# Moving the residual add of the final stage from VectorE to GpSimd, for seven of eight tiles

### Which function is being tuned?

```python
def rmsnorm(x, g):
    xf = x.astype(jnp.float32)
    y = xf * lax.rsqrt(jnp.mean(xf * xf, axis=-1, keepdims=True) + NORM_EPS)
    return (y * g.astype(jnp.float32)).astype(x.dtype)
...
    out = jnp.zeros((T, D), jnp.float32).at[tok_pad].add(y.astype(jnp.float32) * w_pad[:, None])
...
        h_lat = h_lat + g2 * hier_moe(modulate(rmsnorm(h_lat, norm_ffn[layer]), sh2, sc2), *moe_args)
...
    return rmsnorm(h_lat, norm_final)
```

### What was edited?

For tiles 0 to 6, GpSimd adds the residual to the scaled first rows, and VectorE then adds the weighted second rows with one multiply-add. For tile 7, ScalarE does no scaling and GpSimd no add: VectorE does both in a multiply-add on the first rows, followed by the one on the second rows.

```diff
         def a_final(e):
             for i in range(NL_T + 2):
-                if i < NL_T:
+                if i < NL_T - 1:
                     e.wait_ge(*y1_in[i].of(i))
                     e.activation(Yc[:, i, :], Yc[:, i, :], ACT.Copy, scale=w12[:, 0, i:i + 1]).then_inc(*acop.by("first", i))
...
+        def g_final(e):
+            for t in range(NL_T - 1):
+                e.wait_ge(*acop.of("first", t))
+                e.tensor_tensor(Yc[:, t, :], Yc[:, t, :], XO[:, t, :], ALU.add).then_inc(*gmul.by("final", t))
+
         def v_final(e):
             for i in range(NL_T + 2):
                 if i < NL_T:
                     y = Yc[:, i, :]
+                    if i < NL_T - 1:
+                        e.wait_ge(*gmul.of("final", i))
+                    else:
+                        e.wait_ge(*y1_in[i].of(i))
+                        vo.seq(e, e.scalar_tensor_tensor(y, y, w12[:, 0, i:i + 1], XO[:, i, :], ALU.mult, ALU.add))
                     e.wait_ge(*y2_in[i].of(i))
-                    e.wait_ge(*acop.of("first", i))
-                    vo.seq(e, e.scalar_tensor_tensor(y, OT[:, i, :], w12[:, 1, i:i + 1], y, ALU.mult, ALU.add))
-                    e.tensor_tensor(y, y, XO[:, i, :], ALU.add).then_inc(*vmul.by("final_x", i))
+                    e.scalar_tensor_tensor(y, OT[:, i, :], w12[:, 1, i:i + 1], y, ALU.mult, ALU.add).then_inc(*vmul.by("final_x", i))
...
             g_route(e)
             g_experts(e)
+            g_final(e)
```

### Where does the old version spend its time?

One profiled execution on the slowest core, in us unless ns is written; L12 is line 12 of the kernel. 1 busy time (PEld: TensorE's weight loads), 2 busy tenths in 40 slices (PEclk: granted clock), 3 DMA queues, 4 the chain that ended last, 5 costly groups with the idle time before them and its releaser, 6 DMA issues.

```text
span 3893.9 us, 51478 instructions
## 1 busy us (share of the span) xinstructions
PE 3696.6 (95%) x18568; PEld 2590.5 (67%) x18568; DVE 2136.4 (55%) x4141; ACT 1420.1 (36%) x3393; POOL 1167.3 (30%) x1212
## 2 busy tenths in 40 slices
PE   7999899999999999999999999999999999969995
PEld 4888466655788656655677776788888788833331
DVE  4877667345588666445365464444444444464445
ACT  3434556123233555224344443431333322221213
POOL 2255000033126000033043344455444355113331
PEclk9999999999999999999999999999999999979998
DMA  5001310022101232122101001102101211059997
GB/s 209 29 1 46 127 56 23 31 76 82 68 29 44 87 111 96 38 78 71 50 27 43 21 28 72 44 31 91 35 23 43 113 44 35 31 234 365 369 356 294
DMA packets 90871, 355.46 MB, mean 91 GB/s; under 512 B 21224, under 2 KB 53488, under 8 KB 71808
## 3 DMA queue, kind: packets, MB, share of 16 engines
q1 hardware_dynamic: 72192, 313.33, 21.5%
q0 software_dynamic: 18432, 38.85, 2.7%
HBM read 405.50 MB, written 42.02 MB: 115 GB/s over the span
## 4 chain that ended last, share of the span: by engine, by line
PE 75%; DVE 5%; issue 4%; ACT 2%; POOL 2%; DMA 1%; DVEq 0%; PEldq 0%; SPq 0%; PEld 0%; POOLq 0%; ACTq 0%
PE psum L351 20%; PE psum L96 8%; PE psum L90 8%; PE psum L2190 6%; PE psum L4401 6%; PE psum L1486 4%; PE psum L1515 4%; PE psum L4423 3%; PE psum L2908 2%; PE psum L2659 2%; PE psum L2663 2%; PE psum L2683 1%; PE psum L2865 1%; PE psum L509 1%; PE psum L2027 1%
## 5 line engine op out<-in xcount | busy, mean ns | idle before, releaser
L351 PE MATMUL psum<-arena 128*128 128x256 f32 x5264 | 1170.3, 381 | 23.4 <-ACT arena L364 8.3
L351 PEld LDWEIGHTS psum<-arena 128*128 128x128 f32 x5264 | 995.3, 191 | 169.9 <-issue 19.5
L96 PEld LDWEIGHTS psum<-arena 128*128 128x128 f32 (+1 forms) x2948 | 331.6, 142 | 201.3 <-issue 120.5
L96 PE MATMUL psum<-arena 128*128 128x128 f32 (+1 forms) x2948 | 427.7, 280 | 34.4 <-ACT arena L2997 6.0
L90 PE MATMUL psum<-arena 128*128 128x256 f32 (+3 forms) x1408 | 426.8, 457 | 7.3 <-DVEq L223 5.7
L90 PEld LDWEIGHTS psum<-arena 128*128 128x128 f32 x1408 | 263.0, 191 | 138.7 <-issue 90.4
L2190 PE MATMUL psum<-arena 128*128 128x512 f32 x576 | 260.7, 601 | 0.9 <-ACT arena L2314 0.9
L4401 PE MATMUL psum<-arena 128*64 x512 | 229.5, 602 | 4.9 <-issue 3.1
L4402 PE MATMUL psum<-arena 128*64 128x512 f32 x512 | 229.6, 602 | 0.0
L218 DVE SCALAR_TENSOR_TENSOR arena<-arena 128x256 f32<-128x256 f32 (+1 forms) x164 | 131.5, 807 | 135.1 <-ACT arena L215 134.7
L431 POOL TENSOR_TENSOR arena<-arena 128x512 f32<-128x512 f32 x75 | 102.3, 1363 | 333.6 <-PE psum L351 257.1
(11 more groups left out here) (431 smaller groups left out, 6245.8 us busy)
## 6 DMA issues: line engine op xcount, KB each, us to landing
arena<-w_gu SPq DMA_DIRECT2D x32, 2048.0 KB
arena<-w_ada SPq DMA_DIRECT2D x24, 2048.0 KB
arena<-w_dn SPq DMA_DIRECT2D x32, 1024.0 KB
arena<-w_in SPq DMA_DIRECT2D x12, 2048.0 KB
arena<-w_out SPq DMA_DIRECT2D x6, 2048.0 KB
arena<-gate_rows_scratch SPq DMA_DIRECT2D x36, 256.0 KB, 3.4
x_scratch<-arena SPq DMA_DIRECT2D x18, 512.0 KB, 2.8
arena<-x SPq DMA_DIRECT2D x16, 512.0 KB, 10.1
```

The costliest lines, as they stand in the source:

```text
L96: ins = e.transpose(o, i, idn)
L351: ins = e.matmul(P[f.banks[b]][:, 0:c], left[:, k, :], right[:, k, :], start=(k == 0 and i in (1, 4, 5, 6)), stop=(k == 3), skip_group_che ...
```

### What were the times without the change?

| | before |
|---|---|
| time, median of three runs | 3888.07 us (3886.71 to 3890.98) |
| span of the profiled execution | 3893.9 us |
| busy over the span | PE 95%, DVE 55%, ACT 36%, POOL 30% |
| busy from 3860 to 3894 us | PE 0, DVE 29.19 us, ACT 21.11 us, POOL 0 |
| DMA in that stretch | 85% busy, 340 GB/s |

### What was expected?

It took ScalarE's order to bound the last stage: tile 0's sum at 3864.6 us plus three 6.85 us loops put tile 6 at 3885.1, ending about 1.7 us later. It predicted 3889.7 us, range 3886.2 to 3894.5 us.

### Faster or slower?

The edit hardly moved the run time (+0.19%).

The changed kernel takes 3897.61 us (median of 13 runs, 3891.82 to 3907.55); the kernel before, in 13 runs beside it, 3889.11 us. The ratio is 1.0019, with a 95% interval of 1.0011 to 1.0027: slower by 7.4 us by the ratio (0.0019 x 3889.11) and by 8.5 us by the medians. The time lies above the predicted range.

What follows compares the result with a forecast made beforehand.

Steps and rivals of the forecast that it cites:

- predicted range: Time of the whole changed kernel: 3886.2 to 3894.5 us, around a forecast of 3889.7 us.
- within 0.2%: Outcome for the whole kernel: its time differs from the kernel before by at most 0.2%; chance 0.92.
- its sum: Last stage: tile 0's sum at 3864.6, three 6.85 us loops to 3885.1, then six unchanged VectorE instructions; end 1.7 us later.
- ScalarE's order: Last stage: ScalarE scales tile t+2 only after tile t's squares and root, closing a two-tile loop of about 6.85 us.
- three loops: Last stage: three loops of 6.85 us bring tile 6's sum to 3885.1 us, where it was ready at 3883.4.
- Tile 0's sum: Start of the last stage: ready about 1.25 us later through GpSimd's longer add, at 3864.6 instead of 3863.4 us.
- six VectorE instructions behind tile 6's sum: End of the last stage: VectorE runs six instructions after tile 6's sum, before as after the change.
- From the start of a tile's squares to ScalarE's next scaling: Term of the last stage's loop: squares to next scale take 1.62 us (3879.78 to 3881.40).
- strongest way to a slower kernel: Last stage: VectorE and GpSimd hold each other up, GpSimd's adds take 4.6 us each, kernel about 3898 us.
- slower by over 0.2%: Outcome for the whole kernel: over 0.2% slower than the kernel before; chance 0.06.
- four times 2.1 us: Slow case in the last stage: 4.6 us adds cost 2.1 us more each, for tile 0 and three loops.

### Why was the prediction wrong?

**What was measured.** No difference was forecast, 3889.7 us with a range of 3886.2 to 3894.5 us. The changed kernel took 3897.61 us, ratio 1.0019 (1.0011 to 1.0027). By the ratio that is just inside the outcome "within 0.2%", which had been given 0.92, and the interval reaches over that bound. This does not support the forecast: its sum had the last stage longer by 1.7 us, and the stage grew by 6.3 us.

**The main cause.** GpSimd's add, which reads SBUF, and a VectorE instruction with two inputs in SBUF do not run at the same time, so the add was not moved beside VectorE's work but in between it, and there it takes longer: about 2.2 us instead of VectorE's 1.22 us. From GpSimd's first add (3857.93 us) to the end of VectorE's last instruction (3894.05) the changed stage lasts 36.1 us, and this is nearly the sum of both engines, seven adds of 2.2 us (15.4 us) and 17 VectorE instructions at 1.2 us from one to the next (20.4 us). Before, VectorE alone needed 29.8 us from its first instruction on the tiles (3860.82) to the end of its last (3890.64). Both stretches begin 9.7 us into the stage, which is counted from VectorE's last multiplication for the experts, so their difference, 6.3 us, is the growth of the stage from 39.56 to 45.85 us. That it is exclusion was shown by putting the seven adds into the kernel before with nothing waiting for them: the stage of the profiled execution grew by 14.6 us, and the kernel was slower with a ratio of 1.0021 (1.0012 to 1.0031). Memsets of GpSimd in the same places, which read nothing, left the ratio at 0.9997 (0.9987 to 1.0007). That VectorE's second input in SBUF takes part was shown by letting the normalization of the changed kernel read the norm's gain from PSUM: the stage fell from 45.85 to 41.99 us, and the ratio to the kernel before was 1.0001 (0.9993 to 1.0010). What the two engines share inside the chip no run shows.

The Trainium skill, page "SBUF — State Buffer", section "Who interferes with whom", states that a VectorE instruction with two SBUF inputs contends with a GpSimd instruction that reads SBUF, and not with one that only writes it. The traces agree: 3.24 to 3.47 us for the VectorE instructions that the adds held up when nothing waited for them, 1.22 to 1.28 us beside a memset.

**The step that failed.** The prediction let ScalarE's order set the pace: scale, GpSimd's add, multiply-add and squares as one loop of about 6.85 us for two tiles, each at the time that it takes alone, and three loops from tile 0's sum to tile 6's. That GpSimd and VectorE hold each other up was put at nothing in this sum. The ends of the multiply-adds of tiles 0, 2, 4 and 6 (3861.59, 3868.63, 3877.58, 3886.75) give 7.04, 8.95 and 9.17 us, together 25.2 us where 20.6 us were summed. In the trace the 8.95 us are an add, a normalization, an add, a multiply-add, a normalization and a multiply-add, one after another, their ends 2.20, 1.09, 2.20, 1.07, 1.20 and 1.19 us apart. Of these six the sum had counted one add and one multiply-add. The first loop, still without normalizations, came close to its 6.85 us. The missing 4.6 us and the forecast 1.7 us make the 6.3 us.

**What was right.** Tile 0's sum came when forecast: 13.4 us into the stage, against 13.5 us. The six VectorE instructions behind tile 6's sum took 7.3 us, as before. From the start of a tile's squares to ScalarE's next scaling it took 1.61 us (3861.63 to 3863.24), as before. But the loop through ScalarE was not what bound the stage: with ScalarE scaling one tile further ahead, which opens the loop, the stage lasted 45.75 us, no different from the 45.85 us without that.

**The slow case that was named.** The prediction's strongest way to a slower kernel, VectorE and GpSimd holding each other up, was priced at about 3898 us, and "slower by over 0.2%" had a chance of only 0.06. The mechanism was at work, but that the time came out there is in part luck: this case had the end 10.1 us later (1.7 us and four times 2.1 us), where the stage grew by 6.3 us. It came in another share than priced, too: not adds of 4.6 us, but adds of 2.3 to 3.4 us and VectorE instructions of 3.4 us. The trace of the kernel before already showed it, in an early stage where GpSimd's 128x512 adds meet VectorE's 128x1024 additions. VectorE's and GpSimd's rows of its timeline, start us and duration us:

```profile
64.20 1.21 DVE L403 TENSOR_TENSOR arena<-arena 128x1024 f32<-128x1024 f32 x1
64.90 1.64 POOL L431 TENSOR_TENSOR arena<-arena 128x512 f32<-128x512 f32 x1
65.44 2.18 DVE L408 TENSOR_TENSOR arena<-arena 128x1024 f32<-128x1024 f32 x1
66.62 2.14 POOL L435 TENSOR_TENSOR arena<-arena 128x512 f32<-128x512 f32 x1
67.66 2.18 DVE L413 TENSOR_TENSOR arena<-arena 128x1024 f32<-128x1024 f32 x1
```

VectorE's addition takes 1.21 us when no add of GpSimd is running as it begins, and 2.18 us in the alternation. GpSimd's add of 64.90 ends at 66.54, 1.13 us after VectorE's of 64.20 has ended (65.41); VectorE's of 65.44 ends at 67.62, 1.08 us after GpSimd's. So hardly any of the work of the two overlaps. The prediction used the median of the add (1.271 us) in its sum and its longest (2.3 us) only in the slow case. That longest add (2657.33 us) began 0.05 us behind a VectorE addition and ended 1.12 us after it: it was the time of an add that meets VectorE.

### What carries over to other kernels?

Before moving an elementwise instruction from VectorE to GpSimd, look in the trace for a place where the two already work side by side, and compare the shortest with the longest duration of one form there. Where they alternate, an instruction moved to GpSimd is added to VectorE's time, not taken from it: here 2.2 us in place of 1.22 us, seven times. What did run beside GpSimd's add was VectorE work with one tile in SBUF as input: the normalization, once it read the norm's gain from PSUM, took 1.27 us inside an add.

### What did the runs show of the hardware?

An instruction that is held up in this way is recorded as busy, not as idle: VectorE's busy time of one normalization rose from 1.28 to 3.37 us with the same work, and no wait names GpSimd as its cause. The sign is a form with two durations, the longer one of VectorE's 128x1024 forms ending about 1.1 us after GpSimd's add.

GpSimd's add of 128x1024 took 2.34 us with nothing beside it, where VectorE's took 1.22 us before. The Trainium skill, page "GPSIMD Engine Reference", section "4.1 Engine selection", puts GpSimd at about half of VectorE's speed for two-input elementwise work; this trace agrees, with a factor of 1.9.

What is shown here is shown for GpSimd's adds, which read two tiles. A 128x2048 memset of 1.80 us on GpSimd, which reads nothing, delayed no VectorE instruction. An instruction that reads one tile lies in between, as an early stage of the kernel before shows:

```profile
87.84 2.84 POOL L630 TENSOR_SCALAR arena<-arena 128x1024 f32<-128x1024 f32 x1 [10.87 <-ACT arena L482]
88.30 1.79 DVE L876 TENSOR_TENSOR arena<-arena 128x512 f32<-128x512 f32 x2 [0.88 <-ACT arena L803]
```

Two VectorE multiplications with both inputs in SBUF began and ended inside GpSimd's scaling of a tile. They took 1.79 us, where one takes 0.68 us in the median, so they were slowed but not kept waiting to its end. Why is not shown.
